# Fourteen instead of twelve raw weight places, and a new order within the delta-rule units

**Profiler page.** One profiled execution on the slowest core, in us unless ns is written; L12 is line 12 of the kernel. 1 busy time (PEld: TensorE's weight loads), 2 busy tenths in 40 slices (PEclk: granted clock), 3 DMA queues, 4 the chain that ended last, 5 costly groups with the idle time before them and its releaser, 6 DMA issues.

```text
span 1036.1 us, 13671 instructions; the slowest of 8 cores (1027.5 to 1036.1 us)
## 1 busy us (share of the span) xinstructions
PE 866.2 (84%) x5674; PEld 461.3 (45%) x5674; DVE 397.1 (38%) x708; ACT 228.6 (22%) x349; POOL 25.8 (2%) x56
## 2 busy tenths in 40 slices
PE   6998999999999989899988999676766666666666
PEld 4666866765666656566744434111211111111122
DVE  5788576665766666667564201000000000000001
ACT  5632212212212453343333202111111100000000
POOL 3000000000000000000000000000000000000000
PEclk9999999999999999999999999999999999999999
DMA  8873377666676776566999999999999999999995
GB/s 250 243 218 103 94 196 210 175 214 184 179 209 180 220 219 163 166 179 180 284 334 334 331 295 335 340 333 327 344 341 329 343 340 334 336 343 339 334 332 212
DMA packets 65390, 269.98 MB, mean 261 GB/s; under 512 B 8488, under 2 KB 22824, under 8 KB 43568
## 3 DMA queue, kind: packets, MB, share of 16 engines
q1 hardware_dynamic: 64016, 264.90, 81.6%
q0 software_dynamic: 1312, 4.21, 1.0%
HBM read 264.35 MB, written 4.73 MB: 260 GB/s over the span
## 4 chain that ended last, share of the span: by engine, by line
DMA 43%; PE 40%; DVE 13%; issue 2%; ACT 2%; SPq 0%; DVEq 0%; ACTq 0%
DMA w_more<-w_stream_in 20%; PE ps L828 18%; DMA w_raw<-w_stream_in 16%; PE ps L852 9%; PE ps L869 5%; DMA w_late<-w_stream_in 4%; PE ps L874 4%; DMA w_early<-w_stream_in 3%; DVE w_lo L1300 2%; DVE y_t L1309 2%; PE ps L1012 1%; PE ps L860 1%; DVE act L1653 1%; DVE rstd L1666 1%; PE ps L1016 1%
## 5 line engine op out<-in xcount | busy, mean ns | idle before, releaser
L828 PE MATMUL ps<-act,w_hi 128*128 128x512 f32 x768 | 259.4, 419 | 15.8 <-DVE act L1653 8.4
L828 PEld LDWEIGHTS ps<-act,w_hi 128*128 128x128 f32 x768 | 140.4, 192 | 61.7 <-issue 20.7
L1633 DVE TENSOR_TENSOR x<-x,ps 128x256 f32<-128x256 f32 x8 | 3.4, 421 | 414.7 <-PE ps L869 414.7
L828 PE MATMUL ps<-act,w_lo 128*128 128x512 f32 x384 | 154.2, 401 | 0.0
L852 PE MATMUL ps<-w_more,u_f 128*64 128x512 f32 x256 | 62.9, 606 | 35.0 <-DMA w_more<-w_stream_in 34.9
L852 PE MATMUL ps<-w_raw,own_f 128*64 128x512 f32 x360 | 88.5, 602 | 0.0
L828 PEld LDWEIGHTS ps<-act,w_lo 128*128 128x128 f32 x384 | 73.6, 192 | 18.2
L852 PE MATMUL ps<-w_more,gate 128*64 128x512 f32 x224 | 56.8, 620 | 25.4 <-DMA w_more<-w_stream_in 25.2
L852 PE MATMUL ps<-w_raw,gate 128*64 128x512 f32 x192 | 47.7, 605 | 22.3 <-DMA w_raw<-w_stream_in 22.3
L1300 DVE TENSOR_TENSOR w_lo<-w_raw,w_hi 128x1024 fp32r<-128x1024 f32 x41 | 50.1, 1222 | 33.9 <-ACT w_hi L1065 33.7
L1215 ACT ACTIVATE own_sum<-ps 128x512 f32<-128x512 f32 x16 | 9.5, 597 | 227.1 <-PE ps L852 227.1
(11 more groups left out here) (277 smaller groups left out, 970.2 us busy)
## 6 DMA issues: line engine op xcount, KB each, us to landing
w_more<-w_stream_in SPq DMA_DIRECT2D x80, 1024.0 KB, 9.3
w_raw<-w_stream_in SPq DMA_DIRECT2D x125, 512.0 KB, 7.1
w_raw<-w_stream_in SPq DMA_DIRECT2D x57, 1024.0 KB, 9.3
w_late<-w_stream_in SPq DMA_DIRECT2D x20, 1024.0 KB, 9.4
w_early<-w_stream_in SPq DMA_DIRECT2D x20, 512.0 KB, 5.9
w_early<-w_stream_in SPq DMA_DIRECT2D x10, 1024.0 KB, 9.5
kv_scratch<-s_t POOLq DMA_DIRECT2D x16, 256.0 KB, 6.4
x_raw<-x_t_in SPq DMA_DIRECT2D x3, 1024.0 KB, 16.2
```

What stands on the lines that cost most here:

```text
L828: mm = nc.tensor.matmul(ps[:, bank, :], wt[:, SPLIT_INDEX[n] % SPLIT, w], a[:, k, :], start=first and kk == 0 and i == 0, stop=last and kk ...
```

**Starting point.**

| what | us |
|---|---|
| median of three runs | 1039.15 |
| the profiled execution's own time | 1037.81 |
| its span on the slowest core | 1036.1 |
| TensorE busy | 866.2 |
| VectorE busy | 397.1 |
| ScalarE busy | 228.6 |
| bytes read from HBM | 264.35 MB |

**Task.**

```python
h = rms_norm(x, attn_norm)
qkv, z, a, b, xb, yb, gate_gdn, gate_lru = split(h @ w_in)
# q, k, v: causal conv of width 4, SiLU; q and k L2-normalised per head of 128
# g = -exp(a_log) * softplus(a + dt_bias); beta = sigmoid(b)
lower = where(strict, (k_beta @ k.T) * decay, 0)          # per head and chunk
t_inv = inverse(eye + lower)
u, w = t_inv @ v_beta, t_inv @ (k_beta * exp(g))
v_new = u - w @ state                                      # chunk after chunk
out = q_dec @ state + qk @ v_new
state = state * exp(g_last) + k_dec.T @ v_new
o_gdn = rms_norm(out, gdn_norm) * silu(z)
# LRU: xc = conv(xb) + bias; gates r, i = sigmoid(xc @ w_a), sigmoid(xc @ w_x), block-diagonal
o_lru = scan(a, sqrt(1 - a * a) * i * xc) * gelu(yb)
merged = sigmoid(gate_gdn) * (o_gdn @ w_branch_gdn) + sigmoid(gate_lru) * (o_lru @ w_branch_lru)
x = x + merged @ w_out
x = x + square(relu(rms_norm(x, mlp_norm) @ w_up)) @ w_down
return rms_norm(x, final_norm)
```

**Patch.** The weight ring has 14 raw places instead of 12. The room comes from four buffers: two unused ones, a second fold buffer (it now exists only from the output projection on, in room that is free by then), g_bc, which now shares the room of prod_b, and a token mask of 8 instead of 512 columns. The diagonal and the scaling of the Gram matrix are done head by head. The front of a unit (stage 2) stands ahead of stage 1 of the last unit's corrections in STEPS. LRU weights are asked for at stage 8 of a tile instead of stage 6.

```diff
-RAW, SPLIT, LOOK = 12, 2, 1
+RAW, SPLIT, LOOK = 14, 2, 1
-STEPS = [("invert", 0, 0.5), ("apply", 0, 1.5), ("invert", 1, 1.0), ("apply", 1, 2.0), ("invert", 2, 1.0),
-         ("apply", 2, 2.0), ("invert", 3, 4.0), ("invert", 4, 1.8), ("apply", 3, 1.2), ("invert", 5, 1.8),
+STEPS = [("invert", 0, 0.5), ("apply", 0, 1.5), ("invert", 1, 1.0), ("invert", 2, 1.0), ("apply", 1, 1.0),
+         ("apply", 2, 2.0), ("invert", 3, 4.5), ("invert", 4, 1.8), ("apply", 3, 1.2), ("invert", 5, 1.8),
...
-        own_sum = sb("own_sum", [P, 2, COLS])
+        own_sum = sb("own_sum", [P, COLS])
-        token_mask = sb("token_mask", [P, T])
+        token_mask = sb("token_mask", [P, T // TO])
-            ks, vs, g_bc, unused_bc = [sb(n, [P, GH, P], where=unit_inputs) for n in ("ks", "vs", "g_bc", "unused_bc")]
+            ks, vs = [sb(n, [P, GH, P], where=unit_inputs) for n in ("ks", "vs")]
-        unused = sb("unused", [P, KT, TO])
-                    xs, k_s, e_g = decay, vnew, lt
+                    xs, k_s, e_g, g_bc = decay, vnew, lt, prod_b
+                own_sum_b = sb("own_sum_b", [P, COLS], where=past_both)
...
+        def fold_input(i):
+            return own_sum_b if i >= FIRST_PAIRED and (i - FIRST_PAIRED) % 2 == 0 else own_sum
...
                 if u == 0:
                     sp.wait_ge(g_stored, 16)
+                    sp.wait_ge(ab_tok, 1)
                 else:
                     sp.wait_ge(coef_done, u)
+                    if u >= 2:
+                        sp.wait_ge(vnew_done, u - 1)
...
-                    elif job == "lru" and stage == 6 and TILES[index][1] + 2 < HEADS:
+                    elif job == "lru" and stage == 8 and TILES[index][1] + 2 < HEADS:
                         lru_weights(TILES[index][1] + 2)
...
                 elif s == 1:
                     act.wait_ge(lxr_done, u + 1)
+                    if u + 1 < UNITS:
+                        act.wait_ge(coef_done, u + 2)
                     run(prod_b[:, :, :], bank4(B_R), ACT.Copy).then_inc(lxr_copied, 1)
...
-                    if i >= 2:
+                    if i == FIRST_PAIRED:
+                        act.wait_ge(o_ready, 2)
+                        act.wait_ge(vnew_done, UNITS)
+                    elif 0 < i < FIRST_PAIRED:
+                        act.wait_ge(fold_done, i)
+                    elif i > FIRST_PAIRED:
                         act.wait_ge(fold_done, i - 1)
...
-                    chain.then(tt(xts[:, :, :], bank4(B_XT), all_heads(ident[:, :]), ALU.mult))
-                    tt(lt[:, :, :], bank4(B_XT), decay[:, :, :], ALU.mult).then_inc(kk_read, 1)
-                    chain.then(nc.vector.tensor_reduce(sc[:, 8, :], xts[:, :, :], mybir.AxisListType.X, ALU.add))
+                    for h in range(GH):
+                        diagonal = stt(out=xts[:, h, :], in0=bank4(B_XT)[:, h, :], scalar=1.0, in1=ident[:, :],
+                                       op0=ALU.mult, op1=ALU.mult, accum_out=sc[:, 8, h:h + 1])
+                    chain.then(diagonal)
...
-                    dve.wait_ge(kk_read, u + 1)
-                    tt(lt[:, :, :], lt[:, :, :], per_head(sc[:, 6, :]), ALU.mult).then_inc(lt_ready, 1)
+                    for h in range(GH):
+                        decayed_h = stt(out=lt[:, h, :], in0=bank4(B_XT)[:, h, :], scalar=sc[:, 6, h:h + 1], in1=decay[:, h, :],
+                                        op0=ALU.mult, op1=ALU.mult)
+                    decayed_h.then_inc(lt_ready, 1)
```

More of the change, by code:

```diff
@@ L291 @@
 FOLD_TILES = [m for m, t in enumerate(TILES) if t[0] not in WIDE]
+FIRST_PAIRED = next(i for i, m in enumerate(FOLD_TILES) if TILES[m][0] == "o")
 X_TILES = [m for m, t in enumerate(TILES) if t[0] == "x"]
@@ L493, in build_program @@
         kk_done, vt_done, kt_done, ks_done = sem("kk_done"), sem("vt_done"), sem("kt_done"), sem("ks_done")
-        kk_read = sem("kk_read")
         lt_ready, last_cleared, last_ready, xs_ready = sem("lt_ready"), sem("last_cleared"), sem("last_ready"), sem("xs_ready")
@@ L1028, in _ @@
                             mm = narrow(ps[:, bank, f * width + n0:(f + 1) * width],
-                                        own_sum[:, i % 2, f * P:(f + 1) * P], fold[:, :])
+                                        fold_input(i)[:, f * P:(f + 1) * P], fold[:, :])
                         mm.then_inc(fold_done, 1)
@@ L1128, in conv_bias @@
             def conv_bias(i):
-                run(xc[:, :], token_mask[:, :], ACT.Copy, scale=par[:, R_LCB + i:R_LCB + i + 1]).then_inc(bm_ready, 1)
+                run(xc[:, :].rearrange("p (b t) -> p b t", t=TO), token_mask[:, :].unsqueeze(2).to_broadcast([P, T // TO, TO]),
+                    ACT.Copy, scale=par[:, R_LCB + i:R_LCB + i + 1]).then_inc(bm_ready, 1)
             def lru(m, s):
@@ L1211, in fold_step @@
                         act.wait_ge(r_col_ready, r + 1)
-                        run(own_sum[:, i % 2, :], ps[:, bank, :], ACT.Copy, scale=r_col[:, r:r + 1]).then_inc(sum_ready, 1)
+                        run(fold_input(i)[:, :], ps[:, bank, :], ACT.Copy, scale=r_col[:, r:r + 1]).then_inc(sum_ready, 1)
                     else:
                         scale = {"l": 0.25, "o": 0.5}.get(kind, 1.0)
-                        run(own_sum[:, i % 2, :], ps[:, bank, :], ACT.Copy, scale=scale).then_inc(sum_ready, 1)
+                        run(fold_input(i)[:, :], ps[:, bank, :], ACT.Copy, scale=scale).then_inc(sum_ready, 1)
                 if s == 1 and kind == "q":
@@ L1739 @@
     aps["x_t"] = given("x_t", (P, KT, T))
-    aps["token_mask"] = given("token_mask", (P, T))
+    aps["token_mask"] = given("token_mask", (P, T // TO))
     out = nc.dram_tensor("out_t", (P, KT, TO), F32, kind="ExternalOutput").ap()
@@ L1749 @@
         seen[T - end:] = x[:end]
-        token_mask = np.zeros((P, T), x.dtype)
-        token_mask[:, T - end:] = 1.0
+        token_mask = np.zeros((P, T // TO), x.dtype)
+        token_mask[:, (T - end) // TO:] = 1.0
         in_maps.append({f"{name}_in": array for name, array in {
```

**Estimate beforehand.** TensorE was taken to bound the kernel to about 500 us, then DMA at about 335 GB/s. From 1039.15 us, 3.1 us for places and 3 us for unit waits were subtracted: about 1033 us, range 1026 to 1039.5.

**After the run.** The edit saved 1.2% of the run time.

With the whole change the kernel takes 0.9875 of the time before (95% interval 0.9849 to 0.9902): 1026.2 us against 1040.2 us, the medians of four runs each. At 1039 us the ratio is 13.0 us (10.2 to 15.7). The profiled execution took 1026.07 us, its slowest core 1024.3 us. One of the four runs of each kernel was disturbed, as was one of the four of the last experiment; ratios, and the time of that experiment, are of the others.

What follows compares the result with a forecast made beforehand.

Steps and rivals of the forecast that it cites:

- Two limits after each other: Whole kernel: TensorE sets the pace up to about 500 us, then weight transfers do at about 335 GB/s.
- Two more places are worth the bytes they hold: Weight ring, full when the limit changes: two more places hold 1.05 MB, at 335 GB/s 3.1 us off the end.
- Of the 9.0 us of waits for the small products, 3 us are gained: Units before 520 us: TensorE waits 9.0 us for VectorE at the small products; 3 us of it taken as gained.
- A wait costs only its length: TensorE's waits in the units: counted by duration alone, 9.0 us in six waits, with no clock loss added.
- Per-head operations save 0 to 0.7 us per unit: VectorE's unit work: eight 128x128 operations replace four 128x512 ones, 0 to 0.7 us less per unit.
- Waits after 510 us are hidden behind the transfers: TensorE's waits after 510 us: hidden behind the DMA, so no gain was counted there.
- The strongest way to not faster: VectorE's front ahead of corrections delays units: 1 us more wait in eight gives 1041 us; within 0.5% 0.41, slower 0.05.
- Later LRU weights and the single fold buffer cost and gain nothing: Issuing queue: up to 17.5 us less waiting only keeps the ring full, counted as nothing; single fold buffer costs nothing.
- the smaller mask at most 0.5 us: Token mask transfer: 0.23 MB less to fetch, worth at most 0.5 us.

Runs made afterwards that it cites:

- the last experiment: The changed kernel with the new order kept but the front put back to 6.0 parts into a unit: 1022.7 us, ratio 0.9900 to the kernel before.

**Why the direction was right and the size too small.**

The forecast was 6 us less (1033, range 1026 to 1039.5). Measured are 13.0 us less (10.2 to 15.7), 1026.2 us, at the lower edge of the range: the interval of the measurement reaches below it, and that the value lies just inside is luck.

**The main cause is that VectorE gets the Gram matrix of a unit earlier, and no longer makes TensorE wait.** The Gram matrix is what VectorE needs for the front of a unit, the first part of its work for the inverse; TensorE waits for what VectorE prepares behind it for the unit's small products. With the old list of steps put back into the changed kernel, 8.1 of the 13.0 us are lost (ratio to before 0.9953 instead of 0.9875), and the wait of TensorE for the units' small products is 7.4 us up to 500 us instead of 1.0. With only the old order put back and the early front kept (it starts at part 4.0 of a unit), nothing is lost (0.9870, wait 1.6 us). With the new order kept and only the front put back to part 6.0, the ratio is 0.9900 (wait 4.7 us), 3.1 us more than with the early front and the old order on the same chip. Before the change VectorE stood idle for 4.29 us ahead of the front of a unit at 409 us and was then 2.69 us late with the operand that TensorE wanted.

Step by step:

- **Two limits after each other: right.** TensorE sets the pace up to about 500 us, the transfers of weights after it. From 700 to 800 us the rate is 336 GB/s, as before, and the end follows the changeover.
- **Two more places are worth the bytes they hold, 1.05 MB at 335 GB/s, 3.1 us: right.** With twelve places in the changed kernel the ratio is 0.9901, which puts them at 2.7 us, and the loss lies behind the last matmul of the wide tiles (512.2 us to the end, against 509.1 to 510.8 in three kernels with fourteen places).
- **Of the 9.0 us of waits for the small products, 3 us are gained: this term was mis-sized.** 8.0 of the 9.0 us went away, on every core, and with the old list of steps 8.1 us of time come back. The forecast had the reason, more time between the front and the first product, and then took a third of the waits without working out any unit. The units would have shown it: the longest wait is 2.7 us, and VectorE's idle time right ahead of that unit's front, 4.29 us, is more. The other three waits over 1 us (1.39, 2.66 and 1.69 us) also have more idle time ahead of their front (2.11, 2.91 and 4.68 us). An early front turns that idle time into slack for the product, so the whole wait can go.
- **A wait costs only its length: tacit in the forecast, and wrong.** A wait of 2.69 us was followed by slices with a granted clock of 0.59 and 0.56, 1.7 us more. Each core had one such drop between 350 and 430 us before and none after. From the moment at which VectorE takes the first x tile out of PSUM to the last matmul of the wide tiles the clock costs 1.7 us before and 0.2 us after, in the mean of the cores. But new drops behind the waits for k and v values (below) give part of it back, and up to the last matmul of the wide tiles the loss falls only from 5.3 to 4.7 us. Over whole executions the loss falls more, in the mean of the runs from 11.5 to 9.8 us (span times one minus the mean granted clock), but of the 3.0 us by which it falls in the profiled executions 2.3 us lie where the transfers set the pace. It does not order the kernels either: with the new order and the late front the loss is 7.4 us, with the old order and the early front 9.5 us, and the second is the faster.
- **Per-head operations save 0 to 0.7 us per unit: right in length, of no effect that the sum shows.** The front became 0.65 us shorter (5.62 to 4.97 us). With the 512-column operations put back the ratio stays 0.9875, though TensorE waits 0.3 us more for the small products and 0.6 us for the first unit's front; the times can't resolve so little. With the front late the per-head operations change the longest wait from 2.8 to 2.1 us, and the ratio from 0.9969 to 0.9953. The Trainium skill, "Perfetto Trace Analysis", section "Optimizing Scalar/DVE Operations", says that breaking up instructions of VectorE may let work be completed sooner where it causes bubbles on other engines; here it shows mainly with the late front, where that longest wait falls by 0.6 us, and moving the front did more.
- **Waits after 510 us are hidden behind the transfers: right.** Two variants on one chip show it, the new order with the late front and the old order with the early one: between 500 and 600 us TensorE waits 3.9 and 1.2 us for the small products, and from the last matmul of the wide tiles to the end it takes 506.3 and 506.2 us.
- **The strongest way to not faster, VectorE doing the front first and so delaying each unit's rest by 1 us: it did not happen in that form, but a smaller price is there.** The early front wants its k and v values earlier, and TensorE waits for that transfer: 2.8 us in the mean of the cores up to 520 us, up to 3.3 us at once. With the old list of steps put back this wait is gone. In the four cores where the longest of these waits is 2.5 us or more a clock drop follows it. In slices of 2 us after the change, core 3, the transfer's wait ends at 292.6 us:

```profile
290.00:292.00 2.00, 0.00 (x0) 0.00 (x0) 1.84 (x4) 0.00 (x0) 0.00 (x0) 1.00 1.09 241
292.00:294.00 2.00, 1.44 (x7) 1.45 (x7) 0.00 (x0) 0.00 (x0) 0.00 (x0) 0.62 0.83 161
294.00:296.00 2.00, 2.00 (x7) 1.70 (x7) 1.19 (x10) 0.00 (x0) 0.04 (x1) 0.53 0.78 283
```

- **Later LRU weights and the single fold buffer cost and gain nothing, the smaller mask at most 0.5 us: right within the uncertainty.** With the old list of steps and the old 512-column operations but everything else of the change, the ratio is 0.9969, 3.2 us, and the places are 2.7 us of it; all the rest together is about 0.5 us, and the shares stay open. The mask was sized too small: the bytes read fell by 0.26 MB (264.35 to 264.09 MB), not 0.23, which at 335 GB/s would be 0.8 us and not at most 0.5. The wait for room for LRU weights, of which up to 17.5 us were to go, fell from 19.8 to 17.1 us in the mean of the cores.

The 8.8 us by which the wide tiles end earlier in the profiled executions are not all accounted for. Small products (8.0 us), a wait for the front's own result that is gone (0.6) and the clock (0.6) give 9.2 us; the waits for k and v values take 2.8 us back, and the smaller ones, mostly for split weights and folds, about 0.7 us. That leaves 5.7 us; the other 3.1 us have no row of their own and stay open. They show in TensorE's busy time, not in its waits: from 60 us to the last matmul of the wide tiles it is busy for 442.1 us instead of 445.8, of which the clock explains 0.2. The part in which the long waits lie adds up better: from the first x tile to that matmul it takes 178.5 us instead of 185.5, and 6.3 us (small products) + 1.5 us (clock) - 1.1 us (k and v values) = 6.7 us of these 7.0.

**What to carry to other kernels.**

Where one engine waits for another that works through its list in order, look at what the second one did before it was late. If it stood idle just ahead of that work, look whether what it waits for can be handed over sooner; compare the idle time with the wait, in each unit, before a fraction is guessed. Here the idle time was the longer of the two in all four units with waits over 1 us, and nearly all of the waiting went away. Shortening the same work by 0.65 us gained at most 1.7 us, starting it earlier, with the shorter work in place, 8.1 us. In a kernel like this one, whose second half is bound by transfers, time saved ahead of the changeover moves the end, and a buffer counts for its bytes over the rate of transfer (3.1 us by that sum, 2.7 us measured).

**What was not expected of the hardware.**

The granted clock of TensorE fell after quite short idle times. Between 350 and 430 us it fell once in each core of the kernel before, after one of two waits of 2.7 us; with the old list of steps in the changed kernel it fell in five of eight cores after waits of 2.1 us; and in no core between 300 and 430 us where the longest wait was 1.4 us (new order, late front) or 0.8 us (the whole change). So the same wait is followed by a drop in one core and not in another. Each of these drops was over after about 4 us and cost 1.7 us. Between 88 and 110 us most cores of both kernels have drops too: some right after waits of 1.9 to 2.4 us for the split weights, others with no wait just ahead of them, but after sixteen matmuls of 16x16 in 1.9 us (core 0 before: 101.2 to 103.1 us, the clock at half from 103.2 us).

An operation with an accumulated sum is two records, 0.29 us and 0.08 us, yet the next head's operation starts 0.21 us after the last one's: four heads take 0.93 us (453.45 to 454.38 in the unit before 460 us, core 3), where a product and a reduction over 512 columns took 0.69 + 0.68 us. The Trainium skill, "Vector Engine (DVE) Microarchitecture Reference", section "State that persists across instructions", says that the accumulator is read out by an instruction of its own, DVE_READ_ACCUMULATOR; the trace agrees, with its rows of 0.08 us.
